# Layer-norm stage boundaries of a two-block transformer kernel: tiles of one token group beside the sums of the next, exp(-0.5 ln) for the inverse root, later residuals and bias tables

### What does this kernel compute?

```python
def layer_norm(x, g, b):
    xf = x.astype(jnp.float32)
    xc = xf - jnp.mean(xf, -1, keepdims=True)
    var = jnp.mean(xc * xc, -1, keepdims=True)
    return (xc * lax.rsqrt(var + LN_EPS) * g.astype(jnp.float32) + b.astype(jnp.float32)).astype(x.dtype)
...
def modulate(h, shift, scale):
    return h * (1 + scale) + shift
...
def swiglu(a, w13, w2):
    gate, up = jnp.split(a @ w13, 2, axis=-1)
    return (jax.nn.silu(gate) * up) @ w2
...
    for i in range(DEPTH):
...
        h_lat = layer_norm(DEEPNORM_ALPHA * h_lat + m_lat[2] * y_lat, ln_g[i, 0], ln_b[i, 0])
        f_lat = swiglu(modulate(h_lat, m_lat[3], m_lat[4]), ffn_w13[i], ffn_w2[i])
        h_lat = layer_norm(DEEPNORM_ALPHA * h_lat + m_lat[5] * f_lat, ln_g[i, 1], ln_b[i, 1])
...
def rms_norm_2(x, g):
    xf = x.astype(jnp.float32)
    y = xf * lax.rsqrt(jnp.mean(xf * xf, axis=-1, keepdims=True) + EPS)
    return (y * g.astype(jnp.float32)).astype(x.dtype)
```

### What was edited?

The norm is cut into `gather` (mean, centring, squares, their sums, inverse root) and `scale` (the eight input tiles). At a layer-norm boundary only LA's norm is left to the queue; then the scaling of one group and the gathering of the next are issued side by side, tile by tile, and on PE the sums of the next group stand between the product tiles of this one. A group's first blocks are evicted after its successor's sums, and the last step of an FFN eviction (the split of the hidden values) waits for one group more. FFN 0 begins with three blocks a group, as the others did. The inverse root is Ln and then Exp with scale -0.5 on ACT, with the table set named ahead of the wait; the reciprocal on DVE is gone, in retention too. POOL starts a boundary's residuals once the last group's low parts are written. The relative-bias tables start 16 ticks later, the softplus moves from the head of the second mixers into FFN 1's queue, and splitting may run one block further ahead at a boundary. The same reshaping on DVE and POOL, not shown in full, follows that of ACT.

```diff
--- before.py
+++ after.py
...
+LN_EXP = "natural_log_exp_and_others"
...
-LATE_BLOCKS = {"ffn0": 2, "na": 3, "ffn1": 3, "dil": 3, "ffn2": 3}
+LATE_BLOCKS = 3
 STAGE_TICKS = {"ret_out": 2, "down0": 3, "na_out": 3, "down1": 3, "out": 3, "down2": 3}
 LATE_TICKS = 9
+BIAS_LATER = 16
+
+
+GATHER_LATER = {"ln0": 3, "ln1": 3, "ln2": 3, "ln3": 1}
+MEAN_TILE = {"ln0": 1, "ln1": 1, "ln2": 1, "ln3": 0}
 MOBA_TICKS = {"moba_q": 5, "moba_k": 5, "moba_v": 3}
...
@@ -170,14 +176,13 @@
                           ("dve", ("up", layer, f), f"w13_{layer}", (KF + f,), parts)]
         for c, (f0, n) in enumerate(FF_CHUNKS):
             for f in range(f0, f0 + n):
-                if f == 0 and CTX in groups:
-                    self._late(f"ffn{layer}", pair(0), parts)
-                    self.trickle.extend((1, b) for x in ADA_ALL for b in range(KD * x, KD * x + KD))
-                elif f == 0:
+                if f == 0:
                     self._late(f"ffn{layer}", pair(0) + pair(1)[:1], parts)
+                    if layer == 0:
+                        self.trickle.extend((1, b) for x in ADA_ALL for b in range(KD * x, KD * x + KD))
                 else:
                     for by, key, name, index, _ in pair(f):
-                        if f > 1 or key[0] != "gate" or CTX in groups:
+                        if f > 1 or key[0] != "gate":
                             self._linear(by, key, groups, name, *index)
...
-def one_apart(n, begin, end):
+def one_apart(n, begin, end, per=2):
 
     begin(0)
     for k in range(n):
         if k + 1 < n:
             begin(k + 1)
         end(k)
-        if k % 2:
+        if k % per == per - 1:
             yield
 
 
 def at_once(pieces):
     for _ in pieces:
         pass
+
+
+def paced(pieces, wait=2, per=2):
+
+    for _ in range(wait):
+        yield
+    while True:
+        for _ in range(per):
+            try:
+                next(pieces)
+            except StopIteration:
+                return
+        yield
+
+
+def side_by_side(a, b, later):
+
+    for i, _ in enumerate(a):
+        if i >= later:
+            next(b, None)
+    at_once(b)
 
...
-        def together(keys, x, ready, ticks):
+        def together(keys, x, ready, beside):
 
             begun = [begin_product(key) for key in keys]
-            ticked = 0
             for k in range(KD):
                 for o, halves, kt in begun:
                     tile_product(o, halves, kt, x, ready, k)
-                while ticked < ticks * (k + 1) // KD:
-                    bg.tick()
-                    ticked += 1
+                beside(k)
...
-        def layer_norm(name, g):
-            yield
+        def gather(name, g):
+
             T.wait_ge(s["total"], TOTAL_AT[name, g])
             T.wait_ge(s["constants_set"], 1)
             free(4, (s["centred"], KD * (LN_AT[name, g] + 1)))
             matmul(banks[4][:, 0:TOKENS[g]], ones_mean[:, :], total[g], start=True, stop=True).then_inc(s["mean"], 1)
             yield
-            yield
-            yield from square_sums(name, g)
-            if name == "ln3":
-                yield
-                yield from square_sums("mix", g)
-            for _ in range(KD // 2):
-                yield
-
-        def square_sums(name, g):
-            for k in range(KD):
-                square_sum(name, g, k)
-                if k % 2:
+            for sums in (name, "mix") if name == "ln3" else (name,):
+                for k in range(KD):
+                    square_sum(sums, g, k)
                     yield
+
+        def layer_norm(name, g):
+            pieces = gather(name, g)
+            yield
+            next(pieces)
+            yield from paced(pieces)
 
...
-        def stage_start(keys, name, groups):
-
-            for g in PARTS[groups]:
-                bg.finish(norms[g])
-                together([(*key, g) for key, of in keys if g in PARTS[of]], X[g], x_ready(name)(g), LATE_TICKS)
-
-        def ffn(layer, name, norm, sums=None):
+                    if o == KD - 1:
+                        norms[g] = bg.append(rms_norm(rms, g))
+                elif (o, g) == (KD - 1, LA):
+                    norms[g] = bg.append(layer_norm(ln, g))
+
+        def stage_start(keys, name, groups, ln=None):
+
+
+            parts = PARTS[groups]
+            for g, after in zip(parts, (*parts[1:], None)):
+                if g in norms:
+                    bg.finish(norms.pop(g))
+                sums = gather(ln, after) if ln and after is not None else iter(())
+
+                def beside(k):
+                    if ln and (k == MEAN_TILE[ln] or k > MEAN_TILE[ln] + 2):
+                        next(sums, None)
+                    elif not ln and k == 1:
+                        bg.tick()
+
+                together([(*key, g) for key, of in keys if g in PARTS[of]], X[g], x_ready(name)(g), beside)
+                at_once(sums)
...
             groups = FFN_GROUPS[layer]
-            first = [(("gate", layer, 0), groups), (("up", layer, 0), groups)]
-            if CTX not in groups:
-                first.append((("gate", layer, 1), groups))
-            stage_start(first, name, groups)
+            name = before.get("ln") or before["rms"]
+            first = [(("gate", layer, 0), groups), (("up", layer, 0), groups), (("gate", layer, 1), groups)]
+            stage_start(first, name, groups, before.get("ln"))
             for ci, (f0, nf) in enumerate(FF_CHUNKS):
...
@@ -1146,7 +1180,7 @@
 
         def take_free(made):
 
-            end = min(weights["taken"] + AHEAD, len(sched.block_item))
+            end = min(weights["taken"] + AHEAD + 1, len(sched.block_item))
             while weights["split"] < end and sched.cell_free(weights["split"]) <= made:
...
-        def root(name, g, eps):
+        def inverse_root(name, g, eps):
+
+            at = NORM_AT[name, g] + 1
+            nc.scalar.preload_act_table_set(LN_EXP)
             A.wait_ge(s["square_summed"], SQ_AT[name, g, KD - 1] + 1)
             A.wait_ge(s["constants_set"], 3)
-            activation(total[g], banks[SQ_BANK[name, g]][:, 0:TOKENS[g]], ACT.Sqrt, bias=eps_col[eps]).then_inc(s["root"], 1)
-
-        def layer_norm(name, g):
-            at, row = KD * LN_AT[name, g], 2 * WHOLE[g] + 1
-            yield
-            yield
+            activation(total[g], banks[SQ_BANK[name, g]][:, 0:TOKENS[g]], ACT.Ln, bias=eps_col[eps]).then_inc(s["variance_log"], 1)
+            A.wait_ge(s["variance_log"], at)
+            activation(total[g], total[g], ACT.Exp, scale=-0.5).then_inc(s["inverse"], 1)
+
+        def gather(name, g):
+
+            at = KD * LN_AT[name, g]
             for k in range(KD):
                 square(name, g, k, s["centred"], at + k + 1)
-                if k % 2:
-                    yield
-            root(name, g, LN_EPS)
+                yield
+            inverse_root(name, g, LN_EPS)
             yield
             if name == "ln3":
                 for k in range(KD):
                     square("mix", g, k, s["ln3_scaled"], KD * (g == LB) + k + 1, bias=vc("ln_b", 3 * KD + k))
-                    if k % 2:
-                        yield
-                yield from rms_norm("mix", g, scale="g_mix")
-                return
+                    yield
+                inverse_root("mix", g, RMS_EPS)
+                yield
+
...
-        def stage_start(stage, groups, evict_part):
-            for _ in range(LATE_BLOCKS[stage]):
+                if rms and o == KD - 1:
+                    norms[g] = bg.append(rms_norm(rms, g))
+                elif ln and (o, g) == (KD - 1, LA):
+                    norms[g] = bg.append(paced(gather(ln, g)))
+
+        def stage_start(stage, name, groups, evict_part, after_part, ln=None):
+
+
+            for _ in range(LATE_BLOCKS):
                 take(0)
-            for g in PARTS[groups]:
-                bg.finish(norms[g])
-                bg.tick(LATE_TICKS)
+            parts = PARTS[groups]
+            before = None
+            for g, after in zip(parts, (*parts[1:], None)):
+                if g in norms:
+                    bg.finish(norms.pop(g))
+                if ln:
+                    side_by_side(scale(name, g), gather(ln, after) if after is not None else iter(()), GATHER_LATER[ln])
+                else:
+                    bg.tick(LATE_TICKS)
+                if before is not None:
+                    after_part(before)
                 evict_part(g)
                 take_free(sched.late[stage, g])
-
...
@@ -1318,9 +1369,12 @@
                         A.wait_ge(s["ret_squares_added"], 6 * h + 3 * gi + j - 1)
                     activation(u if j else sq, banks[4 + j % 2][:, 0:n], ACT.Square).then_inc(s["ret_squared"], 1)
                     yield
+                nc.scalar.preload_act_table_set(LN_EXP)
                 A.wait_ge(s["ret_squares"], 2 * h + gi + 1)
                 A.wait_ge(s["constants_set"], 3)
```

(143 more changed lines are left out.)

116 lines of the change are left out of this document (47 added, 69 removed).

### What does the profiler show before the change?

The page is one execution under the profiler, slowest core; times in us unless marked ns, Lnnn a source line. Parts: engine busy times, 40 slices in busy tenths (PEclk is TensorE's granted clock), DMA queues, the critical chain, the costliest instruction groups (busy, mean ns, idle before and its releaser), DMA issues.

```text
span 3257.6 us, 39950 instructions
## 1 busy us (share of the span) xinstructions
PE 3014.1 (93%) x16416; PEld 2514.7 (77%) x16416; DVE 1533.9 (47%) x2367; ACT 1001.9 (31%) x1712; POOL 356.0 (11%) x509
## 2 busy tenths in 40 slices
PE   6999999997699999979999599996987999989998
PEld 5868787786688888977877478886766678878887
DVE  6548342425655554355455433335454544343333
ACT  2222222222321221135554232223354443232222
POOL 2011010102600000052320300001100000000000
PEclk9999999998799999989999799998998999999999
DMA  5314111111244433111111142221221122322222
GB/s 221 118 58 147 62 58 49 46 43 36 71 130 130 129 120 101 59 44 52 54 55 59 54 134 100 99 91 52 70 70 65 57 83 94 104 68 101 93 95 72
DMA packets 83270, 272.17 MB, mean 84 GB/s; under 512 B 11407, under 2 KB 16825, under 8 KB 82432
## 3 DMA queue, kind: packets, MB, share of 16 engines
q1 hardware_dynamic: 74320, 248.55, 23.2%
q0 software_dynamic: 7280, 16.68, 1.8%
q10 hardware_dynamic: 1488, 4.38, 0.3%
HBM read 267.36 MB, written 8.95 MB: 85 GB/s over the span
## 4 chain that ended last, share of the span: by engine, by line
PE 82%; DVE 9%; ACT 5%; issue 2%; DMA 1%; POOL 1%; DVEq 0%; ACTq 0%
PE bank L707 24%; PE bank L708 23%; PE bank L710 20%; PE bank L712 3%; PE bank L877 3%; PE bank L957 2%; PE bank L786 2%; PE bank L947 1%; DVE w_lo L1644 1%; ACT w_hi L1139 1%; DVE tmp L1800 1%; DVE total L1747 1%; PE bank L851 1%; PE bank L852 1%; DVE small L2048 1%
## 5 line engine op out<-in xcount | busy, mean ns | idle before, releaser
L707 PE MATMUL bank<-x_lat_hi,w_hi 128*128 128x512 f32 (+1 forms) x2240 | 896.1, 400 | 92.3 <-DVE w_lo L1644 42.0
L708 PE MATMUL bank<-x_lat_lo,w_hi 128*128 128x512 f32 (+1 forms) x2240 | 861.0, 384 | 0.0
L1644 DVE TENSOR_TENSOR w_lo<-w_raw,w_hi 128x1024 fp32r<-128x1024 f32 (+3 forms) x410 | 470.3, 1148 | 605.1 <-ACT w_hi L1139 604.2
L710 PE MATMUL bank<-x_lat_hi,w_lo 128*128 128x512 f32 (+1 forms) x1960 | 753.9, 385 | 0.0
L707 PEld LDWEIGHTS bank<-x_lat_hi,w_hi 128*128 128x128 f32 x2240 | 432.0, 193 | 207.9 <-issue 64.1
L1139 ACT ACTIVATE w_hi<-w_raw 128x1024 fp32r<-128x1024 f32 (+3 forms) x410 | 399.0, 978 | 446.5 <-PE bank L712 312.5
L708 PEld LDWEIGHTS bank<-x_lat_lo,w_hi 128*128 128x128 f32 x2240 | 432.3, 193 | 74.8 <-issue 4.3
L710 PEld LDWEIGHTS bank<-x_lat_hi,w_lo 128*128 128x128 f32 x1960 | 378.2, 193 | 72.5
L707 PE MATMUL bank<-x_ctx_hi,w_hi 128*128 128x256 f32 x864 | 257.3, 298 | 23.6 <-ACT ffn_silu L1169 12.6
L708 PE MATMUL bank<-x_ctx_lo,w_hi 128*128 128x256 f32 x864 | 247.6, 287 | 0.0
L707 PE MATMUL bank<-ffn_hid1hi,w_hi 128*128 128x512 f32 (+1 forms) x672 | 236.5, 352 | 0.8 <-DVE ffn_hid1lo L1864 0.8
(11 more groups left out here) (342 smaller groups left out, 4249.5 us busy)
## 6 DMA issues: line engine op xcount, KB each, us to landing
w_raw<-in_w SPq DMA_DIRECT2D x180, 512.0 KB, 3.2
w_raw<-in_ada SPq DMA_DIRECT2D x88, 512.0 KB, 4.2
w_raw<-in_in SPq DMA_DIRECT2D x62, 512.0 KB, 3.2
w_raw<-in_ret_in SPq DMA_DIRECT2D x48, 512.0 KB, 3.2
w_raw<-in_na_qkv SPq DMA_DIRECT2D x24, 512.0 KB, 3.4
w_raw<-in_w SPq DMA_DIRECT2D x24, 384.0 KB, 3.1
w_raw<-in_ret_out SPq DMA_DIRECT2D x32, 256.0 KB, 2.7
scale_w<-in_ada_scale ACTq DMA_DIRECT2D x2, 2048.0 KB, 20.6
```

Source lines behind the costliest of these rows:

```text
L707: matmul(o, hi, x[0][:, k, :], start=k == 0, stop=False)
L708: matmul(o, hi, x[1][:, k, :], start=False, stop=False)
L710: matmul(o, lo, x[0][:, k, :], start=False, stop=False)
L1644: tensor_tensor(lo, w_raw[:, i % NRAW, 0:n], hi.bitcast(F32), ALU.subtract).then_inc(s["w_used"], 1)
```

### What were the times without the change?

| | before |
|---|---|
| median of 3 runs | 3255.55 us (3255.51 to 3258.52) |
| profiled execution, own time | 3258.88 us |
| its span | 3257.6 us |
| PE busy | 3014.1 us, 93% |
| PE weight load busy | 2514.7 us, 77% |
| DVE busy | 1533.9 us, 47% |
| ACT busy | 1001.9 us, 31% |
| POOL busy | 356.0 us, 11% |
| granted PE clock, mean | 0.967 |
| share of the chain that ended last | PE 82%, DVE 9%, ACT 5%, issue 2% |

### What happened to the run time?

New time over old: 0.9758, so faster.

The changed kernel takes 3178.03 us (median of 4 runs, 3173.03 to 3181.89) against 3256.41 us: a ratio of 0.9758, 95% interval [0.974, 0.9775], 78 us or 2.4% faster.

What follows compares the result with a forecast made beforehand. PE was taken to bound the kernel, idling at norm boundaries. Root 15 us, loads 5, later residuals 5 and filled idle time 20, less a few microseconds lost, made about 42 us off 3255.5: 3214 us, range 3187 to 3244.

Steps and rivals of the forecast that it cites:

- a loss, from more table loads: In retention: more table loads, counted with lost cover elsewhere as a few microseconds against the gain.
- the few microseconds of loss that it took off: Lost cover outside the boundaries and more table loads in retention, a few microseconds together.
- PE bounds the kernel and stands still at the boundaries: Four layer-norm boundaries: stretches of 275 us, PE working 159.7 us and idle 115.3 us, waiting for the last stage's norms.
- The reciprocal goes, about 15 us, the loads about 5 us: Some 12 norms on the path: 1.75 us reciprocal replaced by 0.5 us Exp, 1.28 us table load ahead of its wait.
- The load term: Norms on the serial path: the 1.28 us table load moves ahead of its wait, about 5 us gained.
- The tables pushed back may land on the second mixers: Strongest way to slower: tables 16 ticks later hit second mixers, DVE inputs come late; near 3275 us, slower given 0.08.
- Sums beside tiles, three first blocks, evictions between and softplus fill 20 us, the later residuals give 5: Boundaries, FFN 0 and ln3: rearranged work fills perhaps 20 us of remaining idle time; later POOL residuals count 5 us.
- A low part took 0.88 us beside POOL and 0.41 us without, 16 x 0.47 = 8 us: Context tiles of two boundaries: later residuals stop POOL slowing DVE's low parts, 8 us, of which 5 counted.
- The clock: Boundary stretches: granted clock only 0.74 to 0.82, part of the remaining idle time at a low clock; no separate size.

### Why was the prediction right in direction and too small in size?

The main cause of the measured outcome: the inverse root made on ACT as Ln and Exp, which alone makes the kernel before 38.0 us faster (3219.1 us against 3257.1 us), and the relative-bias tables put 16 ticks later, which alone make it 23.5 us faster (3233.5 us). These two and one more block split ahead, without any rearrangement of the boundaries, give 66 of the 78 us.

The forecast was a gain of 42 us (3214 us, range 3187 to 3244); the measured gain was 78 us (3178.0 us), outside the range. The step that failed is the sum's account of what lies outside the norms at the boundaries. It gave the inverse root in retention only a loss, from more table loads, where the trace with the root alone gives 17.1 us; and it gave the later tables nothing, and named them only as a possible loss, where they alone give 23.5 us. These 40.6 us, the 3.9 us by which the other norms gave more, and the few microseconds of loss that it took off, less some 12 us that the rearrangement fell short, are roughly the 36 us between 42 and 78.

- "PE bounds the kernel and stands still at the boundaries": right. Of 77 us in the span 70 are idle time of PE. Four layer-norm boundaries give 69.3 us, retention 16.5 us, and 8.6 us are given back between ln2 and ln3.
- "The reciprocal goes, about 15 us, the loads about 5 us": the mechanism was right, the place was too narrow. With the root alone everything behind retention gave 23.9 us, against 20. But retention gave another 17.1 us, for which the prediction had only a loss from more table loads. Its four reciprocals of 512 columns took 3.35 us each and its four of 256 columns 1.75 us, and PE waited for the readout behind them. Half of the 17.1 us is idle time (8.5 us), the other half the same matmuls at a higher granted clock (8.6 us). The reciprocals were counted in the norms' tile only, where all have 256 columns, while the change removes them in retention as well.
- The load term itself was not confirmed. Naming the table set ahead of every wait makes 16 loads of 7. In the last norm the load now lies on the chain where there was none (0.42 us square, 1.28 us load, 0.47 us Ln, 0.42 us Exp, against 0.42 us square, 0.78 us PE's sum and its handover, 0.47 us root, 1.75 us reciprocal): 0.8 us are won there, not 1.3. That load was not even needed: the same set had been loaded 9 us earlier and no other one since. No run took the early loads away alone.
- "The tables pushed back may land on the second mixers": the sign was wrong. They had been a load on ln2: PE stood 9.7 us for a table whose load POOL issued only behind the residuals, and 7.0 us for one-hot rows. The prediction read the total idle time of that stretch and did not split it by what it waited for; the list of waits of the trace before held both lines. In the changed kernel, too, undoing the delay alone costs 15.4 us, so the rearrangement does not take its place.
- "Sums beside tiles, three first blocks, evictions between and softplus fill 20 us, the later residuals give 5": together they are the 13 us between 3191.1 us with the three parts and 3178.0 us with the whole change, so this was forecast about twice too high. The changed kernel's four runs spread over 9 us, so the 13 us are uncertain by a few. PE's idle time did fall by 17.8 us between the traces of these two kernels, but its busy time rose by 8.3 us, which the sum had not foreseen; what it is due to was not separated. With the residuals alone put back early the changed kernel took 3183.9 us, 5.8 us more by medians with overlapping intervals; each other part was not tried alone.
- "A low part took 0.88 us beside POOL and 0.41 us without, 16 x 0.47 = 8 us": this took two pieces of the chain of waits, of a tile at its slowest (0.94 us as a whole) and one at its fastest (0.48 us), for all sixteen of the context. Together they took 11.3 us before and 7.7 us after, 3.6 us less, under the 5 that were counted. The 48 low parts of the latents, which it left out, took 9.4 us less of DVE's time.
- One more block split ahead looked like a cause of its own in the traces: PE's waits for the low part of the weights fell from 49.3 to 20.4 us in the changed kernel. Alone it cut them to 19.1 us and the time not at all (ratio 1.0 [0.9991, 1.001]): about 22 of the 30 us came back under other names, and the 8.3 us of idle time that were really gone were made up by matmuls that were busy 7.5 us longer.
- The clock was named and not priced. With Ln and Exp alone PE idles 29.0 us less and is busy 12.0 us less for the same matmuls; with the tables alone 19.4 and 5.4 us. A fifth to a third of each gain is the same matmuls in less time, at a mean granted clock of 0.973 and 0.971 in place of 0.967. In the whole change it is less: idle time gives 70.2 of the 76.9 us of span.

The Trainium skill, TensorE: Matmul & The Clock Gate, section HAM oscillation, describes matmuls that start at the lower clock because a wait lay ahead of them.
The Trainium skill, ScalarE: Activation LUTs, section Table sets, says that Ln and Exp need one load between them, as one set holds both. The trace of the changed kernel agrees: 1.28 us of load, then Ln and Exp with none between.

### What carries over to other kernels?

Price a change of an operation in every place where it stands, by the largest shape: the same reciprocal cost 1.75 us on 256 columns and 3.35 us on 512. Split the idle time of a stretch by what it waited for before pricing what is moved in or out of it; background work that is ticked into a boundary brings its own waits for loads. A wait that vanishes from the list proves nothing until the time moves: most of its idle time can come back under another name, and the matmuls can be busy longer for the rest. And count a table load for every place where the set is named, needed or not.

### What did the runs show of the hardware?

- A wait of 4.5 us of PE was followed by 8 us at a granted clock of 0.65, one of 1.35 us at the same place by 1.00. The 3.2 us of waiting between them were worth 5.7 us of time. Over whole kernels the factor was smaller, and once zero: 41.0 us of span for 29.0 us of idle time with the new inverse root, 24.8 us for 19.4 us with the later tables, 0.8 us for 8.3 us with one more block split ahead.
- An ACT pass was far cheaper than DVE's reciprocal: 0.63 us against 3.35 us on 128 x 512 float32, 0.42 us against 1.75 us on 128 x 256.
- A table set that is named is loaded again even where it is the one last loaded: 1.28 us at 3162.9 us and again at 3171.9 us, with no other load between, in the changed kernel.
- DVE's low parts of the latents (SBUF inputs alone) took 0.95 us in the median while POOL ran its residuals beside them and 0.48 us without.
